# An encoder step on one core: another order of work where one sub-layer hands over to the next

### Which function is being tuned?

```python
def rmsnorm(x, g):
    y = xf * lax.rsqrt(jnp.mean(xf * xf, axis=-1, keepdims=True) + EPS)
    return (y * g).astype(x.dtype)

def ffn_half(x, g_pre, g_post, w_gu, w_dn):
    return x + 0.5 * rmsnorm(swiglu(rmsnorm(x, g_pre), w_gu, w_dn), g_post)

# trunk_layer
x = ffn_half(x, g[0], g[1], w_ffn_gu[l, 0], w_ffn_dn[l, 0])
u = rmsnorm(x, g[2])                      # band and differential attention on u @ w_in
...
x = x + rmsnorm(mix, g[3])
qc = rmsnorm(x, g[4]) @ w_cq[l]           # cross-attention
...
x = x + rmsnorm(oc, g[5])
x = ffn_half(x, g[6], g[7], w_ffn_gu[l, 1], w_ffn_dn[l, 1])
```

### What was edited?

The norm sums of a half block are asked for two blocks sooner on TensorE, the spread three blocks sooner. In `first_chunks`, the hand-overs with a late norm take both slots on half A in pieces of the blocks as they come, all of half A before half B, and half B block by block over both slots; the other hand-overs keep whole sweeps, the low inputs of both halves last. At the layer input `norm_x` moves from block 3 to 5 and `spread_x` from 6 to 7. On ScalarE the second slot's high split stands ahead of half B's root, and half B's squares ahead of the next pair's split. On VectorE the second slot's low split and half B's reciprocal stand right behind half A's updates, ahead of its `u_lo`, and both sums of x ahead of the next pair's second split.

```diff
         def first_chunks(pair, q, norm_late=None, spread_late=None, second=2):
...
+            def one(slot, half, weight, part, k, last=False):
+                u = (u_hi, u_lo)[part]
+                pe.wait_ge((u_hi_ready, u_lo_ready)[part], 16 * q + 8 * half + k + 1)
+                mm = pe.matmul(psum[:, (0, second)[slot] + half, 0:H], weight[:, slot, k * 128:(k + 1) * 128],
+                               u[:, k, half * H:half * H + H], start=(slot, half) in fresh, stop=last and k == KD - 1)
...
+            def sweep(slot, half, weight, part, ks=range(KD), last=False):
+                for k in ks:
+                    mm = one(slot, half, weight, part, k, last)
+                return mm
+
+            pe.wait_ge(w_hi_ready, 2 * pair + 1)
+            if norm_late:
+                sweep(0, 0, w_hi, 0, range(4))
+                pe.wait_ge(w_lo_ready, 2 * pair + 1)
+                sweep(0, 0, w_lo, 0, range(4))
+                norm_late()
+                sweep(0, 0, w_hi, 0, range(4, 6))
+                sweep(0, 0, w_lo, 0, range(4, 6))
+                pe.wait_ge(w_hi_ready, 2 * pair + 2)
+                sweep(1, 0, w_hi, 0, range(6))
+                sweep(0, 0, w_hi, 0, range(6, KD))
+                sweep(0, 0, w_lo, 0, range(6, KD))
+                sweep(1, 0, w_hi, 0, range(6, KD))
+                spread_late()
+                pe.wait_ge(w_lo_ready, 2 * pair + 2)
+                sweep(1, 0, w_lo, 0)
+                sweep(0, 0, w_hi, 1, last=True)
+                sweep(1, 0, w_hi, 1, last=True)
                 for k in range(KD):
...
+                    for slot in range(2):
+                        one(slot, 1, w_hi, 0, k)
+                        one(slot, 1, w_lo, 0, k)
+                for slot in range(2):
+                    sweep(slot, 1, w_hi, 1, last=True).then_inc(chunk_done, 1)
+            else:
+                sweep(0, 0, w_hi, 0)
+                pe.wait_ge(w_lo_ready, 2 * pair + 1)
+                sweep(0, 0, w_lo, 0)
+                pe.wait_ge(w_hi_ready, 2 * pair + 2)
+                sweep(1, 0, w_hi, 0)
+                pe.wait_ge(w_lo_ready, 2 * pair + 2)
+                sweep(1, 0, w_lo, 0)
+                for slot in range(2):
+                    sweep(slot, 1, w_hi, 0)
+                    sweep(slot, 1, w_lo, 0)
+                for slot in range(2):
+                    for half in range(2):
+                        mm = sweep(slot, half, w_hi, 1, last=True)
+                    mm.then_inc(chunk_done, 1)
...
             def early(k):
-                if k == 4:
+                if k == 2:
                     norm_y(l, st, 0)
-                if k == 8:
+                if k == 5:
                     spread_y(l, st, 0)
...
             def norms(k):
-                if k == 3:
+                if k == 5:
                     norm_x(q, 4)
-                if k == 6:
+                if k == 7:
                     spread_x(q, 0, 4)
                     spread_x(q, 1, 5)
...
             for k in range(4, 6):
                 high(q, 0, k, gain)
+            cut_second()
             root_late()
             for k in range(6, KD):
                 high(q, 0, k, gain)
-            cut_second()
...
             for k in range(KD):
                 high(q, 1, k, gain)
-            cut_hi(pair + 1, 0)
             for p in range(4):
                 square_x(q, 1, p)
+            cut_hi(pair + 1, 0)
             cut_hi(pair + 1, 1)
...
+            if later:
+                later()
             if gain is not None:
                 dve.wait_ge(x_ready, 8 * q + 4 * half + 4)
                 for k in range(KD):
                     low(q, half, k, gain)
-                    if later:
-                        later(k)
...
             sum_x(q, 0)
             fold_x(q, 1)
+            sum_x(q, 1)
             cut_lo(pair + 1, 1)
-            sum_x(q, 1)
...
                 if p == 2:
                     add_y(l, st, 8)
-                if p == 3:
-                    recip_y(l, st, 1)
-
-            def later(k):
-                if k == 3:
+
+            def later():
+                if more:
                     cut_lo(after, 1)
+                recip_y(l, st, 1)
```

More of the change, by code:

```diff
@@ L683, in first_chunks @@
         def first_chunks(pair, q, norm_late=None, spread_late=None, second=2):
-            def sweep(slot, bank, half, weight, part, first=False, last=False):
-                for k in range(KD):
[L687 to L713, removed]
+            fresh = {(slot, half) for slot in range(2) for half in range(2)}
+            def one(slot, half, weight, part, k, last=False):
[3 more added lines that the diff above has]
+                               u[:, k, half * H:half * H + H], start=(slot, half) in fresh, stop=last and k == KD - 1)
+                fresh.discard((slot, half))
+                return mm
@@ new lines, in sweep @@
+            def sweep(slot, half, weight, part, ks=range(KD), last=False):
+                for k in ks:
+                    mm = one(slot, half, weight, part, k, last)
+                return mm
+            pe.wait_ge(w_hi_ready, 2 * pair + 1)
[16 more added lines that the diff above has]
+                sweep(1, 0, w_hi, 1, last=True)
+                for k in range(KD):
+                    for slot in range(2):
[18 more added lines that the diff above has]
+                    mm.then_inc(chunk_done, 1)
@@ L1802, in between, with later @@
                     add_y(l, 2, 11)
[L1803 to L1808, removed]
+            def later():
+                cut_lo(crossed + 2, 1)
+                recip_y(l, 2, 1)
             update_half(l, 2, y_mix, 0, 6, between, later)
```

### What does the profiler show before the change?

One profiled execution on the slowest core, in us unless ns is written; L12 is line 12 of the kernel. 1 busy time (PEld: TensorE's weight loads), 2 busy tenths in 40 slices (PEclk: granted clock), 3 DMA queues, 4 the chain that ended last, 5 costly groups with the idle time before them and its releaser, 6 DMA issues.

```text
span 2676.4 us, 47971 instructions
## 1 busy us (share of the span) xinstructions
PE 2561.2 (96%) x19513; PEld 2433.8 (91%) x19513; DVE 1226.1 (46%) x2107; ACT 930.2 (35%) x1698; POOL 41.9 (2%) x119
## 2 busy tenths in 40 slices
PE   6999999999999899999999999999998998999998
PEld 6999998996588799999989999989865978999998
DVE  4444325435747554442254442254457565444323
ACT  3222223225644532222232222232256554322221
POOL 1000000001000000000000000000010000000000
PEclk9999999999999999999989999999999999999999
DMA  6233333332023123333222223233411321222331
GB/s 182 83 88 91 93 90 95 99 110 86 17 88 103 48 71 88 88 93 93 70 72 86 86 86 98 84 97 113 126 34 48 95 79 48 86 86 86 94 87 67
DMA packets 383971, 229.80 MB, mean 86 GB/s; under 512 B 6636, under 2 KB 371198, under 8 KB 383840
## 3 DMA queue, kind: packets, MB, share of 16 engines
q1 hardware_dynamic: 378272, 206.59, 26.4%
q0 software_dynamic: 4368, 16.92, 1.9%
q10 hardware_dynamic: 1200, 4.46, 0.4%
HBM read 214.39 MB, written 18.79 MB: 87 GB/s over the span
## 4 chain that ended last, share of the span: by engine, by line
PE 87%; DVE 7%; ACT 3%; DMA 2%; issue 1%; SPq 0%; DVEq 0%; ACTq 0%
PE psum L635 73%; PE psum L610 4%; PE psum L873 4%; PE psum L691 2%; PE psum L898 2%; DVE w_lo L1397 2%; PE psum L900 1%; ACT w_hi L1071 1%; DVE x L1435 1%; PE psum L650 1%; DVE u_lo L1392 1%; PE psum L887 1%; DVE y_mix L1432 0%; DMA w_raw<-in_w_ckv 0%; DMA w_raw<-in_w_ffn_gu 0%
## 5 line engine op out<-in xcount | busy, mean ns | idle before, releaser
L635 PE MATMUL psum<-u_hi,w_hi 128*128 128x272 f32 x3840 | 813.9, 291 | 24.0 <-DVE w_lo L1397 15.3
L635 PE MATMUL psum<-u_hi,w_lo 128*128 128x272 f32 x3840 | 805.3, 288 | 0.0
L635 PE MATMUL psum<-u_lo,w_hi 128*128 128x272 f32 x3840 | 804.2, 288 | 0.0
L1071 ACT ACTIVATE w_hi<-w_raw 128x1024 fp32r<-128x1024 f32 (+1 forms) x336 | 376.6, 1121 | 1108.2 <-PE psum L635 1039.1
L635 PEld LDWEIGHTS psum<-u_hi,w_hi 128*128 128x128 f32 x3840 | 608.1, 189 | 29.1 <-DVE w_lo L1397 18.3
L635 PEld LDWEIGHTS psum<-u_lo,w_hi 128*128 128x128 f32 x3840 | 609.3, 189 | 0.0
L635 PEld LDWEIGHTS psum<-u_hi,w_lo 128*128 128x128 f32 x3840 | 605.7, 189 | 0.0
L1397 DVE TENSOR_TENSOR w_lo<-w_raw,w_hi 128x1024 fp32r<-128x1024 f32 (+1 forms) x336 | 436.4, 1300 | 324.1 <-ACT w_hi L1071 323.9
L635 PE MATMUL psum<-h_hi,w_hi 128*128 128x272 f32 x1408 | 307.5, 290 | 0.4
L635 PE MATMUL psum<-h_lo,w_hi 128*128 128x272 f32 x1408 | 304.7, 287 | 0.0
L635 PE MATMUL psum<-h_hi,w_lo 128*128 128x272 f32 x1408 | 304.6, 287 | 0.0
(11 more groups left out here) (226 smaller groups left out, 2346.6 us busy)
## 6 DMA issues: line engine op xcount, KB each, us to landing
w_raw<-in_w_ffn_gu SPq DMA_DIRECT2D x176, 512.0 KB, 3.8
w_raw<-in_w_ffn_dn SPq DMA_DIRECT2D x64, 704.0 KB, 4.6
w_raw<-in_w_in SPq DMA_DIRECT2D x48, 512.0 KB, 3.7
w_raw<-in_w_out SPq DMA_DIRECT2D x16, 512.0 KB, 4.0
w_raw<-in_w_ckv SPq DMA_DIRECT2D x16, 512.0 KB, 4.1
bias_tab_dram<-bias_rev_dram POOLq DMA_DIRECT2D x1, 5120.0 KB, 21.1
table<-bias_tab_dram SPq DMA_DIRECT2D x16, 320.0 KB, 3.1
out<-k_nat POOLq DMA_DIRECT2D x4, 1024.0 KB, 5.0
```

Source lines behind the costliest of these rows:

```text
L635: pe_last[0] = pe.matmul(psum[:, bank + part, 0:c1 - c0], w, xx[:, c0:c1], start=s0, stop=s1)
L1071: return act.activation(out, src, ACT.Copy, scale=scale)
```

### What were the times without the change?

| | us |
|---|---|
| time, median of 3 runs (lowest to highest) | 2677.23 (2673.36 to 2683.79) |
| the profiled execution's own time | 2678.19 |
| its span | 2676.4 |
| TensorE matmuls busy | 2561.2 (96%) |
| VectorE busy | 1226.1 (46%) |
| ScalarE busy | 930.2 (35%) |
| one high split of a weight slot (line 1071, `w_hi<-w_raw`), mean | 1.12 |
| one low split (line 1397, `w_lo<-w_raw,w_hi`), mean | 1.30 |

### Faster or slower?

Run time stayed within half a per cent, down by 0.2%.

| | before | after |
|---|---|---|
| time, median (20 runs each), us | 2677.64 | 2672.91 |
| span of the profiled execution, us | 2676.4 | 2673.5 |
| TensorE busy, us | 2561.2 | 2559.2 |

The ratio is 0.998, 95% interval 0.9971 to 0.999: 4.7 us faster, 0.2%.

A forecast was written before the change was run, and what follows sets the result against it. The prediction took VectorE's chain to set the end at five hand-overs, with TensorE paying in waits and a halved rate. Gains of 11 us there and 2.5 us at the layer inputs gave 2664 us, range 2651 to 2676.

The forecast's parts named there:

- Five hand-overs: After an FFN, after cross-attention and between layers: next pair 3.1 us sooner, or 1.3 at halved clock; 2.2 taken, 11 us.
- The mechanism: At the hand-overs: 32 high products of half B run under its updates; u_lo, chunk_done and two splits precede the next pair.
- The first half's norm two blocks sooner: At the hand-overs: gains little, as its second weight split waits for a chunk of TensorE, an expected 0.3 us.
- The cross-query projections: Cross-query projections: set by VectorE's sums, so they stay as they were; no gain or loss forecast.
- Layer inputs: Both layer inputs: 2.1 us sumx wait mostly goes, r_pre is left little covered; some 1.2 us each remain, 2.5 us.
- The strongest way to the other side: Five hand-overs: short gaps keep the clock halved into the next pair, adding 3 us each: 2690 us; slower given 0.09.

### Why was the prediction wrong in size?

The main cause of the measured outcome, 4.7 us (0.2%) faster: the change runs half B of the first pair of a projection block by block, while VectorE still updates half B. That wins some 11 us at five hand-overs, and most of it is given back behind waits, where TensorE now comes back at half its clock. The largest loss, 4.5 us, lies at the two cross-query projections, where the new order made TensorE's wait longer. With only half B put back into whole sweeps the kernel took 2684.1 us instead of 2672.9; with only the old order put back at the cross-query projections it took 2668.4 us.

- Five hand-overs, 11 us forecast (2.2 each): the sum is right, and that is partly luck. The profiles show 11.2 us: 2.5, 3.0 and 3.1 behind an FFN, but only 1.1 and 1.5 behind cross-attention. The 2.2 was taken between 3.1 us, if the clock recovered, and 1.3 us, if it stayed halved. The clock did recover behind the FFNs (1.00 in half B from layer 0 to layer 1) and hardly behind cross-attention (0.88 over the two hand-overs before, 0.87 and 0.94 after). The mechanism was the one named: the high products run under the updates, the low inputs `u_lo` set the end, and the next pair waits for its splits. From layer 0 to layer 1 the next pair was forecast 3.1 us sooner with the clock recovered and came 3.0 us sooner; TensorE ran its 48 products of half B at a granted clock of 1.00, where before 26 products took 6.25 us at a granted clock of 0.50. Half B's updates indeed started no sooner. One count was off: before the change 42 products, not 48, were left when half B's last `u_hi` came.
- The first half's norm two blocks sooner, forecast to gain little, with a wait of 0.3 us at the second weight split: VectorE waited 0.31 us there at each hand-over behind an FFN. From layer 0 to layer 1 half A's updates began 0.7 us sooner, but VectorE then lost 0.64 us at the first split, where it had not waited before.
- The cross-query projections were said to be set by VectorE's sums of x and to stay as they were: this is the step that failed most. VectorE's sums do set the end there. But the new order lets TensorE finish early, and its wait for them grew from 0.7 to 2.5 us. The forecast took waiting for the same end as free. It is not: after the longer wait the 39 matmuls from the sums to the fourth block of the next chunk took 6.05 and 7.62 us instead of 4.59 and 4.60, at granted clocks of 0.73 and 0.57 instead of 1.00. That is 4.5 us. With 18 useless products put into the wait, the stretch took 4.60 us and the kernel 2668.5 us: the idle time costs by the clock after it.
- Layer inputs, 2.5 us forecast from moving the norm of x: 0.1 us came. The wait for the sums went, as forecast, but TensorE came back from its 1.47 us wait for a weight split (0.45 and 0.47 us before) at half clock, and 30 products took 5.56 us, against 4.02 with that wait filled. Where the clock stayed up the step was worth more than the 1.25 us forecast for each: with the wait filled, and also with half B in whole sweeps and a wait of 0.45 us, the stretch to the next chunk but one took 9.5 us at each input, where it took 11.0 us both before and after the change. The kernel with the wait filled was not faster for it (2673.6 us, changed kernel 2672.9); in its profile 1.6 us came back at the cross-query projections and 2.3 us in the attention ahead of them. Why is open.
- The FFNs were not in the forecast and lost 2.6 us. All enter their loop after the same 2.67 us wait for a split. In the first 10 us of the three loops behind a late norm the clock fell in one of three before (79, 68 and 79 products begun), in none of three with half B in sweeps (80, 79, 80), and in all twelve of the changed kernel and the three other variants that keep half B block by block (67 to 69). So the loss goes with the block-by-block order in these six profiles, though wait and work in the 18 us ahead of it are alike (116 or 117 products). Why an equal wait costs the clock in one kernel and not in the other was not tried.
- The strongest way to the other side named the right cost in the wrong place: it had TensorE stay at half clock through the hand-over and into the next pair, adding 3 us at each of five. None of the five became longer. Behind the FFNs the clock stayed up through the hand-over and fell, if at all, in the wait behind it.

So the forecast's 13.5 us lose 4.5 at the cross-query projections, which the runs show, 2.4 at the layer inputs and 2.6 in the FFNs, which are read from the profiles. That leaves 4.0; the profiled executions lie 2.9 apart and the medians 4.7.

### What carries over to other kernels?

A wait of TensorE that ends no later than before can still cost: look at the granted clock of the stretch behind it, and compare the same products there, not only the end of the wait. Work that only has to be done by a later point is worth holding back to stand in such a wait; finishing early and idling was slower here than the old, less eager order. When hand-overs use two forms of one routine, change only the form that the profile asks for: the other branch here cost 4.5 us.

### What did the runs show of the hardware?

- TensorE's clock has two levels here: 272-column products follow each other at 0.125 us at full clock (2.4 GHz) and at 0.227 us at a granted clock of 0.50 (1.2 GHz). The slow stretch can begin some products after the wait: behind the 2.49 us wait at layer 0's cross-query projection the first products after the sums still ran at full rate and the later ones did not; at layer 1, after a wait of the same 2.49 us, the slow rate was there from the first one. So one wait cost 1.5 us and its twin 3.0. With 18 products in these waits the clock was 1.00 behind both.
- The same code with the same 1.47 us wait took 9.48 us in some executions and 10.9 to 11.0 in others. The Trainium skill, "TensorE: Matmul & The Clock Gate", Part 1 (the HAM clock gate), says of the start of a kernel that the count of slow products differs from run to run. These profiles show the like in the middle of a kernel: two of six such stretches were at full clock. Ahead of the three FFNs behind a late norm the same 1.47 us wait cost no clock in the changed kernel: the 6.2 to 6.3 us behind it ran at a granted clock of 1.00.
- Useless work can pay: 18 products added per cross-query projection made the kernel 4.4 us faster (2668.5 for 2672.9 us). It need not: 11 products in the wait at each layer input brought those stretches from 11.0 to 9.48 us and the kernel nothing (2673.6 us).
